# Weight-block loads beside the row gathers: from SyncE's DMA queue into the gathers' own queue

## What was changed

The blocks from the third of the HGRN2 layer's second half up to the last one ahead of the second block's second half, 45 in all, are no longer issued by SyncE. GpSimd issues each in its own queue, ahead of the gathers of a fixed step: the step of the segment in which TensorE uses the slot's old block for the last time, plus four. Before it does, it waits for that last use as SyncE did. These blocks have semaphores of their own. The other blocks stay with SyncE.

```diff
+        BESIDE_GATHERS = range(marks["hgrn_in1"] + 2, marks["in21"])
+
+        def w_ready(i):
+            return sem(f"w_beside{i % 2}" if i in BESIDE_GATHERS else f"w_ready{i % 2}")
+
         def load_weights(sp):
-            for i, src in enumerate(stream):
+            for i in range(len(stream)):
+                if i in BESIDE_GATHERS:
+                    continue
                 if i >= 2:
                     slot_free(sp, i - 2)
...
+                load_weight(sp, i)
+
+        def load_weight(eng, i):
+            src, dst = stream[i], wslot(i)
...
+            eng.dma_start(dst, src).then_inc(w_ready(i), 16)
...
         def w_arrived(pe, i):
-
-            n = i // 2 + 1
-            for c in (marks["attn_out0"], marks["attn_out1"]):
-                if i >= c and i % 2 == c % 2:
-                    n += 1
-            pe.wait_ge(sem(f"w_ready{i % 2}"), 16 * n)
+            same = [j for j in range(i % 2, i + 1, 2) if (j in BESIDE_GATHERS) == (i in BESIDE_GATHERS)]
+            n = len(same) + sum(c in same for c in (marks["attn_out0"], marks["attn_out1"]))
+            pe.wait_ge(w_ready(i), 16 * n)
...
+        LAST_SEGS = ([2, 4, 6, 8, 10, 12, 14, 16, 25, 27, 31, 33, 34], [2, 4, 6, 8, 10, 12, 24, 26, 30, 32, 33],
+                     [2, 4, 6, 8, 10, 12, 24, 26, 30, 32, 33], [4, 6, 8, 9, 11, 13, 15, 17, 31, 38, 40, 42])
+        FREED_AT = [w * STEPS + (first_step, seg_step, seg_step, seg2_step)[w](seg) for w in range(TILES // 2) for seg in LAST_SEGS[w]]
+        LOADED_AT = {i: FREED_AT[i - 2 - marks["hgrn_in1"]] + 4 for i in BESIDE_GATHERS}
+
         def rows_pool(pool):
             mods_pool(pool)
             for w in range(TILES // 2):
                 if w == 2:
                     window_pool(pool)
-                for v, tile, s in ORDERS[w]:
+                for n, (v, tile, s) in enumerate(ORDERS[w]):
+                    for i in BESIDE_GATHERS:
+                        if LOADED_AT[i] == w * STEPS + n:
+                            slot_free(pool, i - 2)
+                            load_weight(pool, i)
                     gather_pool(pool, v, 2 * w + tile, s)
             zero_slots(pool)
```

More of the change, by code:

```diff
@@ L135, in load_weights @@
                     expert_weights_sp(sp, [EXPERT_AT[i]])
[L136 to L148, removed]
+                load_weight(sp, i)
+        def load_weight(eng, i):
+            src, dst = stream[i], wslot(i)
+            if i in (marks["attn_out0"], marks["attn_out1"]):
+                dst = dst.rearrange("p k n -> p (k n)").rearrange("p (j n) -> p j n", n=D)
+                for a in range(2):
+                    eng.dma_start(dst[64 * a:64 * a + 64], src[a]).then_inc(w_ready(i), 16)
+                return
+            if i in (marks["conv_out0"], marks["conv_out1"]):
+                dst = dst.rearrange("p k n -> p (k n)").rearrange("p (j n) -> p j n", n=D)
+            elif i in (marks["keys01"], marks["keys0"], marks["keys1"]):
+                dst = keys_raw(i)
+            elif src.shape[2] != 512:
+                dst = dst[:, :, 0:src.shape[2]]
+            eng.dma_start(dst, src).then_inc(w_ready(i), 16)
         def slot_free(sp, i):
```

## What the kernel has to compute

```python
def peer_ffn(xn, w_q, subkeys, u, v):
    ...
    def block(args):
        xc, ec, gc = args
        hid = jnp.einsum('cd,ced->ce', xc, jnp.take(u, ec, axis=0)).astype(jnp.float32)
        w = (gc * jax.nn.gelu(hid, approximate=False)).astype(xc.dtype)
        return jnp.einsum('ce,ced->cd', w, jnp.take(v, ec, axis=0))
```

## Baseline

| | before |
|---|---|
| time, median of 3 | 2810.48 us (2802.27 to 2820.6) |
| profiled execution | 2802.89 us |
| its span | 2801.3 us |
| PE busy | 2013.3 us (72%) |
| DVE busy | 1478.2 us (53%) |
| POOL busy | 1146.8 us (41%) |
| ACT busy | 484.4 us (17%) |
| granted TensorE clock, mean | 0.858 |
| DMA over the span | 970.70 MB, mean 347 GB/s |

### Its profile

The page is one execution under the profiler, slowest core; times in us unless marked ns, Lnnn a source line. Parts: engine busy times, 40 slices in busy tenths (PEclk is TensorE's granted clock), DMA queues, the critical chain, the costliest instruction groups (busy, mean ns, idle before and its releaser), DMA issues.

```text
span 2801.3 us, 37028 instructions
## 1 busy us (share of the span) xinstructions
PE 2013.3 (72%) x14537; PEld 1262.3 (45%) x14537; DVE 1478.2 (53%) x3358; ACT 484.4 (17%) x818; POOL 1146.8 (41%) x1343
## 2 busy tenths in 40 slices
PE   5999495688484577583797467658799878877763
PEld 3666273435153434353644156324377555434431
DVE  2777699852877612967412986583136332212213
ACT  2203121021101410101511011110112211111111
POOL 1111245765665655755455665557300012111111
PEclk8999798898697798796899678879899979999876
DMA  8996499999999999999789999979754558999996
GB/s 311 341 363 234 179 367 402 406 402 360 404 398 404 390 373 338 396 402 406 292 338 342 393 390 403 376 269 407 309 215 151 194 212 364 405 427 414 416 428 240
DMA packets 268247, 970.70 MB, mean 347 GB/s; under 512 B 28029, under 2 KB 34277, under 8 KB 255815
## 3 DMA queue, kind: packets, MB, share of 16 engines
q0 software_dynamic: 171328, 608.19, 56.4%
q1 hardware_dynamic: 90480, 353.93, 32.2%
q10 hardware_dynamic: 6296, 6.57, 0.7%
HBM read 951.92 MB, written 16.68 MB: 346 GB/s over the span
## 4 chain that ended last, share of the span: by engine, by line
DMA 32%; PE 30%; DVE 19%; POOL 8%; issue 7%; ACT 2%; SPq 1%; POOLq 0%; DVEq 0%; ACTq 0%
PE psum L196 17%; DMA arena<-in_peer_u_dram,arena 9%; POOL arena L457 8%; DVE arena L469 7%; DMA y_slots<-arena 7%; DMA arena<-in_peer_v_dram,arena 7%; PE psum L562 5%; DMA arena<-in_w_up_dram 5%; DMA arena<-in_ada_w_dram 2%; PE psum L1451 2%; DVE arena L663 1%; PE psum L2405 1%; DMA arena<-in_hgrn_w_in_dram 1%; DVE arena L1923 1%; DMA arena<-in_w_out_dram 1%
## 5 line engine op out<-in xcount | busy, mean ns | idle before, releaser
L196 PE MATMUL psum<-arena 128*128 128x256 f32 (+3 forms) x3784 | 974.6, 418 | 68.0 <-DMA arena<-in_w_in_dram 18.5
L196 PEld LDWEIGHTS psum<-arena 128*128 128x128 f32 x3784 | 708.3, 198 | 349.5 <-issue 234.2
L469 DVE CUSTOM_DVE_ANT_0 arena<-arena,psum 128x1024 f32<-128x1024 f32 x512 | 597.1, 1217 | 147.1 <-DMA arena<-in_peer_u_dram,arena 146.0
L457 POOL DMA_INDIRECT arena<-in_peer_v_dram,arena x512 | 496.3, 969 | 361.0 <-PE psum L562 190.6
L457 POOL DMA_INDIRECT arena<-in_peer_u_dram,arena x512 | 487.9, 953 | 334.2 <-DVE arena L469 169.1
L562 PE MATMUL psum<-arena 128*32 128x512 f32 x2048 | 306.6, 729 | 195.0 <-DMA arena<-in_peer_v_dram,arena 195.0
L2480 POOL DMA_DIRECT2D y_slots<-arena x188 | 93.4, 497 | 399.4 <-DVE arena L2466 375.6
L2405 PE MATMUL psum<-arena 128*32 128x256 f32 x3008 | 193.2, 414 | 69.9 <-DMA arena<-in_w_up_dram 58.8
L562 PEld LDWEIGHTS psum<-arena 128*32 128x32 f32 x2048 | 68.1, 123 | 376.5 <-issue 368.4
L2405 PEld LDWEIGHTS psum<-arena 128*32 128x32 f32 x3008 | 103.4, 120 | 146.3 <-issue 95.5
L2466 DVE COPY arena<-psum 128x256 f32<-128x256 f32 x47 | 20.0, 425 | 253.7 <-DMA y_slots<-arena 247.7
(11 more groups left out here) (366 smaller groups left out, 1942.0 us busy)
## 6 DMA issues: line engine op xcount, KB each, us to landing
arena<-in_w_gate_dram SPq DMA_DIRECT2D x32, 2048.0 KB, 19.0
arena<-in_w_up_dram SPq DMA_DIRECT2D x32, 2048.0 KB, 23.5
arena<-in_w_down_dram SPq DMA_DIRECT2D x32, 2048.0 KB, 16.5
arena<-in_ada_w_dram POOLq DMA_DIRECT2D x20, 2048.0 KB, 11.0
arena<-in_hgrn_w_in_dram SPq DMA_DIRECT2D x16, 2048.0 KB, 16.5
arena<-in_w_in_dram SPq DMA_DIRECT2D x14, 2048.0 KB, 18.2
arena<-in_peer_w_q_dram SPq DMA_DIRECT2D x8, 2048.0 KB, 13.8
arena<-in_kv_w_dram SPq DMA_DIRECT2D x8, 2048.0 KB, 19.7
```

Source lines behind the costliest of these rows:

```text
L196: last = pe.matmul(o, lhsT=lhs(k), rhs=rhs(k), start=start and k == 0, stop=stop and k == n - 1)
L457: pool.indirect_dma_start(RING(n, k), None, (U_TAB, V_TAB)[v], bass.IndirectOffsetOnAxis(ap=at, axis=0))\
L469: last = dve.tensor_tensor_reduce(out=row, in0=row, in1=bank(XB0, 0, D), scale=1.0, scalar=0.0, op0=ALU.mult, op1=ALU.add, accum_out=par_s ...
```

## On the chip

Change in run time: +0.27%.

The changed kernel took 2818.61 us (median of 42 runs, 2808.69 to 2831.77) against 2810.32 us (median of 42, 2797.32 to 2822.93) for the kernel before. The ratio is 1.0027 with a 95% interval of 1.0017 to 1.0036: slower by some 8 us, and clear of noise.

What follows compares the result with a forecast made beforehand. The prediction took the DMA engines to bound most of 350 to 2010 us. 10 to 30 us fewer PE waits and gaps against 5 to 20 us of held gathers gave about 10 us gained: 2800 us, range 2760 to 2850.

Steps and rivals of the forecast that it cites:

- The DMA engines bound the kernel where eight of eleven stretches show a share of 0.97 or more: From about 350 to 2010 us, DMA bounds most of the time; the other three 150 us stretches show 0.92 to 0.94.
- The bytes stay, so they take the same 233 us either way: From 350 to 2010 us, nearly all of 92.80 MB changes queue; at 398 GB/s it takes 233 us in either.
- In one queue a block lands after 20 us as before, and sooner only where PE is the limit: In GpSimd's queue a block takes 5 us, behind up to twelve gathers (15 us) where the DMA engines are full.
- 10 to 30 us fewer waits of PE: Gain claimed from fewer PE waits for blocks and fewer gaps in the three unfilled stretches: 10 to 30 us.
- 5 to 20 us of held gathers: Cost claimed for GpSimd waiting on slots before it gathers on, mostly covered by gathers already queued: 5 to 20 us.
- 42 us of issues on GpSimd, on an engine with room: 45 block issues added to GpSimd, 42 us in all, on an engine with 50 of 150 us free.
- The loads move at the same rate in either queue: From 350 to 2010 us, the 45 moved loads were to run at 398 GB/s in GpSimd's queue or SyncE's.
- The way to the other side, 45 loads at 1.5 us each, about 2870 us: Rival: slot waits outlast the ring, TensorE gets blocks later, 68 us lost; chance of slower by over 1%: 0.26.

Runs made afterwards that it cites:

- the late kernel: The changed kernel: 45 blocks issued by GpSimd at fixed gather steps, against the kernel before; 2818.61 us, ratio 1.0027.

## Review

### Why the prediction was wrong

The forecast was 2800 us, ten less than before, from fewer waits of TensorE; measured were 2818.61 us, slower by a ratio of 1.0027 (1.0017 to 1.0036). The time lies in the range given, 2760 to 2850 us, but on the other side of the kernel before. The step of its argument that failed is the one behind the gain: it took the blocks to be issued at the same moments as before, and their bytes to cost the same wherever they are moved. (A gather step below is one of the 64 of a window, four gathers for one tile.)

**The main cause** is that the fixed gather steps issue the first window's blocks up to 40 us later than SyncE did, though the slots are free. Some 2.3 MB, about one block, thus leave a stretch in which VectorE sets the pace (its first 16 steps: busy 116.6 us in 122.3 us, 46.7 MB moved) and come into the next, which the DMA engines bound: its 16 gather steps took 100.1 us in place of 93.7, at 404 and 406 GB/s. Over the eight kernels profiled they took 99.8 to 100.2 us in the four with late blocks and 93.7 to 94.7 us in the four without. It is the timing and not the queue: with all blocks left in SyncE's queue and only the first window's 13 held back to those steps, the same 16 steps took 99.8 us and the kernel was slower by a ratio of 1.0036 (1.0021 to 1.0051); with all 45 held back in this way, 1.0023 (1.0010 to 1.0037). That this is the larger of the two causes rests on comparing these ratios, whose intervals overlap; how much of the changed kernel's own 8 us it makes is not shown.

**A second cause** is GpSimd's queue in the last window. There the input, attention output and convolution output blocks come within 6 us of the same moment of the window as before, but steps 24 to 32 took 66.4 us in place of 57.0, and steps 16 to 32 together 125.5 in place of 119.1. With only that window's ten blocks in GpSimd's queue steps 24 to 32 took 67.1 us and the kernel was slower by 1.0020 (1.0008 to 1.0031); with blocks issued at the same steps from SyncE's queue they took 57.6 us. With the attention output and convolution output blocks given back to SyncE the ratio was 1.0006 (0.9990 to 1.0023), which leaves it undecided what these two bring. Whether gathers behind blocks or GpSimd's waits for slots make the loss is open; the waits in this window came to 9 us in all, no more than in the second (10 us), which lost nothing.

Point by point:

- *The DMA engines bound the kernel where eight of eleven stretches show a share of 0.97 or more.* This misread the stretch from 350 to 500 us. Its DMA share is 1.00, but at 386 GB/s, and VectorE is busy 144.1 of its 150 us; the stretch from 800 us, at a share of 1.03, moves 405. In 16 steps of the first window the late kernel moved 358 GB/s in place of 382 at nearly the same length, 124.1 us and 122.3. So there was room, and the change gave it up. The two stretches of the kernel before (PE, PEld, DVE, ACT and POOL busy us, granted clock, DMA share, GB/s):

```profile
350.00:500.00 150.00, 108.03 (x503) 80.92 (x502) 144.10 (x317) 26.80 (x44) 80.56 (x82) 0.86 1.00 386
...
800.00:950.00 150.00, 81.86 (x304) 57.02 (x304) 112.08 (x196) 27.30 (x45) 86.28 (x93) 0.74 1.03 405
```

- *The bytes stay, so they take the same 233 us either way.* The bytes stayed (970.70 MB in both), but not where they are moved. This is the step that failed: 2.3 MB left a stretch that VectorE paced, which got no shorter, and cost 6.4 us in one that the DMA engines filled; the bytes alone are 5.7 us at its 404 GB/s, an estimate. The prediction moved loads from queue to queue and never asked at which moment they would now be issued, though the diff names the steps.
- *In one queue a block lands after 20 us as before, and sooner only where PE is the limit.* Half right. The attention's query and output blocks landed as late as before (20.7 and 18.4 us, 20.2 and 19.7 before). But kv blocks landed after 13.3 us in place of 19.7, and the first window's HGRN2 input blocks, where VectorE set the pace, after 11.3 in place of 18.0. The Trainium skill, "DMA: Bandwidth & Descriptors", section "Queues, rings and completion order", says that each DMA engine takes turns between the queues that have work, a packet at a time. The landing times before fit that: a 2 MB block, 5 us worth of bytes at 404 GB/s by estimate, took 15 to 24 us to land (medians by kind of block) beside gathers in another queue. How it shares the engines with gathers of its own queue no run here shows.
- *10 to 30 us fewer waits of PE.* The sign was wrong: TensorE's idle time before its dense matmuls rose from 68.0 to 96.3 us. The shorter journey was taken as won, with the moment of issue unchanged, and it does not make up for a start up to 40 us later: HGRN2 blocks were waited for 18.1 us between 345 and 2040 us, 8.8 before. The late steps do this by themselves, for with all blocks in SyncE's queue, held to the same steps, the idle time was 104.3 us; with only the last window's blocks moved it was 70.4. Some of the rise lies ahead of the change (10.5 us of waits for HGRN2 blocks before 345 us, 4.3 before).
- *5 to 20 us of held gathers.* The waits for slots came to 33.5 us in 14 waits. They are not a sum that is lost: the second window, with 10 us of them, took 406.7 us on average in the three kernels with its blocks in GpSimd's queue and 408.4 us in the five others.
- *42 us of issues on GpSimd, on an engine with room.* POOL's busy time rose by 41.8 us (1146.8 to 1188.6), as worked out, and in steps 0 to 16 of the first window, with POOL busy 70.8 us in place of 66.1, VectorE's 116.62 us of work did not change.
- *The loads move at the same rate in either queue.* Right: steps 16 to 32 of the first window ran at 406 GB/s before and at 404 after. The same page of the Trainium skill, section "Issuing engines are not separate DMA queues", says that all issuing engines end on the same 16 DMA engines and that using several saves only issue time. On the rate the trace agrees, by the two figures just given; but one queue was not without cost, as the last window shows.
- *The way to the other side, 45 loads at 1.5 us each, about 2870 us.* 45 times 1.5 is 68 us, which gives 2878 us from the median of before; 2870 fits its profiled execution. The sign of this rival came true, its size did not: the kernel lost 8 us. It names the wait at the slot and TensorE's next block coming later in turn, and not the step that sets the issue.

What stays open is how the costs add up. Moving the first window's seven early blocks forward again in GpSimd's queue gave the six microseconds back where they were lost (94.7 us in place of 100.1), but the kernel still took 1.0033 (1.0020 to 1.0046) of the time before, where 1.0005 was expected. So undoing the main cause in this way did not make the changed kernel faster. The last window's loss (1.0020) is still in it, and so are the fixed steps of the other 38 blocks, with 77.5 us of idle time before TensorE's dense matmuls in place of 68.0; whether these cost the rest was not tried. Nor does the queue add measurably to the late steps: 1.0023 (1.0010 to 1.0037) with all blocks late in SyncE's queue, 1.0027 (1.0017 to 1.0036) in the changed kernel. Likewise the kernel with all but the last window's blocks in GpSimd's queue took 1.0028 (1.0013 to 1.0044), as much as the full change. The two causes are each shown alone, by runs whose interval lies above 1; that their sum is the 1.0027 is not.

### What to carry to other kernels

When a load is moved to another issuer, ask first at which moment it will now be issued, and which engine bounds the stretch it leaves and the stretch it enters: prefetches belong into stretches that a compute engine paces. Here the queue that issued as soon as the slot was free found such room by itself, while the steps put by hand were too late in the first window. Read GB/s and the busy time of the other engines beside a DMA share of 1.00 before calling a stretch bound by DMA.

### What the runs showed of the hardware

A block goes out in packets of about 2 KB from SyncE's queue and of about 4 KB from GpSimd's. Over the whole execution the kernel before shows

```profile
q0 software_dynamic: 171328, 608.19, 56.4%
q1 hardware_dynamic: 90480, 353.93, 32.2%
```

and the kernel after

```profile
q0 software_dynamic: 193696, 696.80, 64.7%
q1 hardware_dynamic: 44688, 265.32, 23.5%
```

so the same 88.61 MB were 45792 packets in q1 and 22368 in q0. The rate of a filled stretch did not change with it (406 and 404 GB/s).

The DMA share does not fall where the rate does. While the attention output block is loaded (two loads of 1 MB to 64 partitions each), the kernel before shows in 10 us stretches

```profile
1770.00:1780.00 10.00, 2.55 (x12) 1.90 (x10) 0.58 (x2) 0.60 (x1) 4.83 (x6) 0.83 1.03 261
```

and the kernel after

```profile
1790.00:1800.00 10.00, 8.83 (x41) 5.45 (x42) 0.00 (x0) 0.00 (x0) 4.79 (x6) 0.83 1.03 234
```

A share of 1.03 goes with 261 and 234 GB/s here and with 403 to 406 in steps 16 to 32 of the first window, in either queue. In the kernel after, the gathers issued behind this block came late, and VectorE stood idle for 18.98 us, by the timeline (start, duration, instruction, idle time before it):

```profile
1777.63 1.37 POOL L150 DMA_DIRECT2D arena<-in_w_attn_out_dram  x2
...
1781.62 0.99 POOL L464 DMA_INDIRECT arena<-in_peer_u_dram,arena  x1 [2.62 <-PE psum L569]
...
1802.11 0.79 POOL L158 DMA_DIRECT2D arena<-in_w_conv_out_dram  x1 [2.44 <-PE psum L203]
...
1804.40 1.22 DVE L476 CUSTOM_DVE_ANT_0 arena<-arena,psum 128x1024 f32<-128x1024 f32 x1 [18.98 <-DMA arena<-in_peer_u_dram,arena]
```

The kernel before has such a wait too:

```profile
1786.55 1.22 DVE L469 CUSTOM_DVE_ANT_0 arena<-arena,psum 128x1024 f32<-128x1024 f32 x1 [15.97 <-DMA arena<-in_peer_u_dram,arena]
```

So it comes with the slow stretch in either queue. Why the rate falls was not tried.
